# First value groups on half-split units with a third bank, gated rows turned before the memory head is folded, and a new order of the last heads' steps and of the split tables

**Profiler page.** One profiled execution on the slowest core, in us unless ns is written; L12 is line 12 of the kernel. 1 busy time (PEld: TensorE's weight loads), 2 busy tenths in 40 slices (PEclk: granted clock), 3 DMA queues, 4 the chain that ended last, 5 costly groups with the idle time before them and its releaser, 6 DMA issues.

```text
span 495.1 us, 7102 instructions; the slowest of 8 cores (489.0 to 495.1 us)
## 1 busy us (share of the span) xinstructions
PE 470.3 (95%) x2702; PEld 409.4 (83%) x2702; DVE 379.3 (77%) x510; ACT 305.5 (62%) x423; POOL 23.4 (5%) x16
## 2 busy tenths in 40 slices
PE   6999999999999999987999999998988999999993
PEld 3999889999889988777788888887877688888883
DVE  4687646662566537779889897999997889998885
ACT  3656364442445326557766975958885597778761
POOL 0000000000000010000004500020010000020000
PEclk9999999999999999988999999999998999999998
DMA  8998421241213225699999999898999999999601
GB/s 221 326 340 296 147 86 48 82 127 44 86 46 125 87 85 162 188 312 335 336 329 311 349 334 327 239 324 314 321 338 335 318 337 329 346 304 344 250 1 42
DMA packets 32022, 114.77 MB, mean 232 GB/s; under 512 B 3690, under 2 KB 4074, under 8 KB 31988
## 3 DMA queue, kind: packets, MB, share of 16 engines
q1 hardware_dynamic: 29668, 107.76, 65.8%
q10 hardware_dynamic: 2320, 6.56, 4.0%
HBM read 113.78 MB, written 0.52 MB: 231 GB/s over the span
## 4 chain that ended last, share of the span: by engine, by line
PE 85%; DVE 9%; issue 2%; ACT 2%; DMA 1%; ACTq 0%; SPq 0%; DVEq 0%
PE ps L492 25%; PE ps L493 24%; PE ps L494 24%; DVE low L474 4%; PE ps L762 2%; PE ps L813 2%; DMA raw<-w 1%; PE ps L499 1%; PE ps L702 1%; PE ps L701 1%; PE ps L852 1%; PE ps L1061 1%; PE ps L1150 1%; DVE memT L474 0%; ACT high L469 0%
## 5 line engine op out<-in xcount | busy, mean ns | idle before, releaser
L474 DVE TENSOR_TENSOR low<-raw,high 128x1024 fp32r<-128x1024 f32 x190 | 225.1, 1240 | 20.4 <-ACT high L469 20.2
L469 ACT ACTIVATE high<-raw 128x1024 fp32r<-128x1024 f32 x190 | 190.3, 1055 | 17.1 <-PE ps L494 14.3
L492 PE MATMUL ps<-high,rTh 128*128 128x512 f32 (+1 forms) x208 | 81.7, 393 | 2.9 <-DVE rTl L989 2.7
L494 PE MATMUL ps<-high,rTl 128*128 128x512 f32 (+1 forms) x208 | 80.3, 386 | 0.0
L493 PE MATMUL ps<-low,rTh 128*128 128x512 f32 (+1 forms) x208 | 80.2, 386 | 0.0
L492 PE MATMUL ps<-high,xTh 128*128 128x256 f32 (+1 forms) x208 | 61.7, 297 | 2.5 <-DVE low L474 2.5
L493 PE MATMUL ps<-low,xTh 128*128 128x256 f32 (+1 forms) x208 | 61.2, 294 | 0.0
L494 PE MATMUL ps<-high,xTl 128*128 128x256 f32 (+1 forms) x208 | 61.2, 294 | 0.0
L492 PEld LDWEIGHTS ps<-high,rTh 128*128 128x128 f32 x208 | 39.1, 188 | 10.9 <-DVE rTl L989 3.4
L494 PEld LDWEIGHTS ps<-high,rTl 128*128 128x128 f32 x208 | 39.1, 188 | 8.1
L493 PEld LDWEIGHTS ps<-low,rTh 128*128 128x128 f32 x208 | 39.2, 188 | 7.2
(11 more groups left out here) (129 smaller groups left out, 728.0 us busy)
## 6 DMA issues: line engine op xcount, KB each, us to landing
raw<-w SPq DMA_DIRECT2D x190, 512.0 KB, 14.4
B<-bias ACTq DMA_DIRECT2D x12, 512.0 KB, 3.3
raw<-xT SPq DMA_DIRECT2D x8, 512.0 KB, 11.6
raw<-memT SPq DMA_DIRECT2D x4, 512.0 KB, 9.9
wsT<-wsT SPq DMA_DIRECT2D x1, 768.0 KB, 8.8
X<-x SPq DMA_DIRECT2D x1, 512.0 KB, 5.8
out<-X SPq DMA_DIRECT2D x2, 256.0 KB, 2.0
folds<-folds ACTq DMA_DIRECT2D x1, 96.0 KB, 9.3
```

The costliest lines, as they stand in the source:

```text
L469: nc.scalar.activation(high, raws[RAW_SLOT[u]][:, :], ACT.Copy).then_inc(sem("unit_high"), 1)
L474: nc.vector.tensor_tensor(low, raws[RAW_SLOT[u]][:, :], high.bitcast(F32), ALU.subtract).then_inc(sem("unit_low"), 1)
L492: nc.tensor.matmul(dst, xh, wh, start=first, stop=False)
L494: return nc.tensor.matmul(dst, xl, wh, start=False, stop=last)
```

**Timings so far.**

| | us |
|---|---|
| median of the timed runs | 496.06 |
| fastest of them | 496.04 |
| the profiled execution, its own time | 496.93 |
| its span on the slowest core (core 3) | 495.1 |
| spans of all cores | 489.0 to 495.1 |
| TensorE busy on core 3 | 470.3 (95%) |
| VectorE busy | 379.3 (77%) |
| ScalarE busy | 305.5 (62%) |

**Computes.**

```python
for i in range(2):                                   # DEPTH
    mk, mv = split(mem @ w_mem_kv[i])                # 256 memory tokens, 4 heads of 64
    if i == 0:
        q, k, v, qm = split(x @ a_w_in)              # 12 heads of 64
        mix = dilated_attention(q, k, v)             # causal bands (128,1), (512,4), (2048,16)
    else:
        u, v, qm = split(x @ b_w_in)
        mix = gelu(u) * (W_s @ layer_norm(gelu(v)) + b_s)   # in chunks of 128 rows
    mo = softmax(qm @ mk.T / 8) @ mv                 # memory head
    x = layer_norm(ALPHA * x + concat(mix, mo) @ w_out[i])
    f = (silu(x @ w_gate[i]) * (x @ w_up[i])) @ w_down[i]   # d_ff = 2816
    x = layer_norm(ALPHA * x + f)
```

**Patch.** The two first units of the list become v 0 0 and x 0, followed by x 1 and v 0 1; SyncE still loads x 0 first. The splits of these four, and of x 2 and x 3, are made in halves of 512 columns, with counters of their own (`first_high`, `first_low`). TensorE starts with the first half of the sum over k of value groups 0 and 1, which needs v 0 0 alone, and adds the second half of both when v 0 1 is there; group 2 goes to bank 2. The zero matmuls ahead are three calls, not four.

In layer 0's attention, the scores of a head stand one value group later in the list. At the end, `("wo", 0, 0)` stands ahead of the scores of head 10, so that the scores of heads 10 and 11 follow one another, and `("wo", 0, 1)` ahead of fold 4. The copies of the filling memory groups out of PSUM become a step of their own (`fill`): for norm 0 behind the first gate tile, for norm 1 behind the first input tile.

In layer 1's mixer the gated rows are turned right behind the spatial product, ahead of the memory head's weighing (`A m1`); its output tiles 0 and 1 run between that weighing and the fold, and tiles 6 and 7 come after 2 and 3. A bank of the output product moves from 1 to 5. Both split tables are new from end to end, and with them the raw buffer of most units. No arithmetic is added, removed or changed.

```diff
-    units = [("x", 0), ("v", 0, 0), ("v", 0, 1)] + [("x", c) for c in range(1, KT)]
+    units = [("v", 0, 0), ("x", 0), ("x", 1), ("v", 0, 1)] + [("x", c) for c in range(2, KT)]
...
-OUT_ORDER = (6, 7, 0, 1, 2, 3, 4, 5)
+OUT_ORDER = ((6, 7, 0, 1, 2, 3, 4, 5), (0, 1, 2, 3, 6, 7, 4, 5))
...
+ATTENTION = (("k", 0, 0), ("qturn", 0), ("k", 0, 1), ("k", 1, 0), ("S", "m0"), ("k", 1, 1), ("v", 1, 0), ("T", "m0"), ("S", 0),
...
+             ("v", 2, 7), ("S", 9), ("k", 5, 0), ("T", 8), ("k", 5, 1), ("A", 8), ("T", 9), ("wo", 0, 6), ("wo", 0, 7),
+             ("A", 9), ("wo", 0, 0), ("S", 10), ("S", 11), ("wo", 0, 1), ("F", 4), ("T", 10), ("wo", 0, 2), ("wo", 0, 3),
+             ("A", 10), ("T", 11), ("wo", 0, 4), ("A", 11), ("F", 5), ("wo", 0, 5))
+
+SPATIAL = (("b", 0, 0), ("fill", 1), ("b", 1, 0), ("qturn", 1), ("b", 2, 0), ("S", "m1"), ("b", 2, 1), ("b", 3, 0),
+           ("T", "m1"), ("sgu",), ("sturn", 0), ("sturn", 1), ("sums",), ("A", "m1"), ("wo", 1, 0), ("wo", 1, 1), ("F", "m1"),
+           ("wo", 1, 2), ("wo", 1, 3), ("wo", 1, 6), ("wo", 1, 7), ("tail", 2))
...
-    s += [("wo", 0, 6), ("wo", 0, 7), ("A", 9), ("S", 10), ("wo", 0, 0), ("S", 11), ("F", 4), ("wo", 0, 1), ("T", 10),
-          ("wo", 0, 2), ("wo", 0, 3), ("A", 10), ("T", 11), ("wo", 0, 4), ("A", 11), ("F", 5), ("wo", 0, 5)]
...
-            s += [("b", 0, 0), ("b", 1, 0), ("qturn", 1), ("b", 2, 0), ("S", "m1"), ("b", 2, 1), ("b", 3, 0), ("T", "m1"), ("sgu",), ("A", "m1"),
-                  ("F", "m1"), ("wo", 1, 6), ("wo", 1, 7), ("sturn",)] + [("wo", 1, k) for k in OUT_ORDER[2:-TAIL]] + [("tail", 2)]
+            s += SPATIAL
...
-        s += [("xturn", 2 * L), ("g", L, 0), ("u", L, 0)]
+        s += [("xturn", 2 * L), ("g", L, 0)] + ([("fill", 0)] if L == 0 else []) + [("u", L, 0)]
...
-HIGHS_AT = (5, 0, 1, 0, 1, 0, 2, 2, 1, 0, 0, 1, 0, 3, 0, 0, 0, 1, 2, 0, 1, 0, 0, 4, 0, 0, 2, 0, 1, 0, 0, 0, 0, 1, 0, 0, 0,
+HIGHS_AT = (5, 1, 1, 1, 0, 1, 0, 3, 0, 0, 0, 3, 0, 0, 1, 0, 1, 0, 2, 0, 0, 0, 0, 2, 1, 4, 0, 0, 1, 0, 0, 0, 1, 0, 0, 0, 0,
...
+    OPENING = (("x", 0, 0), ("v", 0, 0), ("v", 0, 1), ("x", 1, 0), ("x", 0, 1), ("x", 1, 1), ("v", 1, 0), ("v", 1, 1))
+    OPENING = [(UNIT_OF[("x", i) if kind == "x" else ("v", 0, i)], h) for kind, i, h in OPENING]
+    HALVED = [UNIT_OF["v", 0, 0], UNIT_OF["v", 0, 1]] + [UNIT_OF["x", c] for c in range(4)]
...
+    def low_half(dve, u, h):
+        dve.wait_ge(*((sem("unit_high"), u + 1) if h else (sem("first_high"), FIRST_AT[u])))
+        high, low = split_into(u)
+        nc.vector.tensor_tensor(low[:, half(h)], raws[RAW_SLOT[u]][:, half(h)], high[:, half(h)].bitcast(F32),
+                                ALU.subtract).then_inc(sem("unit_low" if h else "first_low"), 1)
...
-        return bank(2 + g[2] if fills_norm(g) else GROUP_AT[g] % 2, n)
+        return bank(2 + g[2] if fills_norm(g) else 2 if g == ("v", 0, 2) else GROUP_AT[g] % 2, n)
...
     def group_pe(pe, g):
+        if g[:2] == ("v", 0) and g[2] < 4:
+            if g[2] == 0:
+                open_values_pe(pe, 0, range(4))
+                open_values_pe(pe, 1, range(4))
+            elif g[2] == 3:
+                pe.wait_ge(*group_out(GROUPS[GROUP_AT[g] - 2]))
+            open_values_pe(pe, g[2], range(4, KT) if g[2] < 2 else range(KT)).then_inc(sem("group_done"), 1)
+            return
...
-              ((4, 0, 512), (5, 512, 256), (7, 768, 256)), ((2, 0, 512), (3, 512, 256), (1, 768, 256)),
+              ((4, 0, 512), (5, 512, 256), (7, 768, 256)), ((2, 0, 512), (3, 512, 256), (5, 768, 256)),
...
+        for u in (1, 0):
+            load_unit(sp, u)
         for u, name in enumerate(UNITS):
-            load_unit(sp, u)
+            if u >= 2:
+                load_unit(sp, u)
...
-    AWAKE = {("v", 0, 0): (4, 7), ("T", "m1"): (2, 7), ("norm", 2): (5, 0)}
+    AWAKE = {("v", 0, 0): (3, 7), ("T", "m1"): (2, 7), ("norm", 2): (5, 0)}
```

More of the change, by code:

```diff
@@ L94, in step_list @@
[L94 to L99, removed]
[L101 to L102 removed]
+    s += ATTENTION
@@ L132, in tail_units @@
 def tail_units(i):
-    return [UNIT_OF["wo", 1, k] for k in OUT_ORDER[-TAIL:]] if i == 2 else [UNIT_OF["d", i // 2, k] for k in range(FF // P)[-TAIL:]]
+    return [UNIT_OF["wo", 1, k] for k in OUT_ORDER[1][-TAIL:]] if i == 2 else [UNIT_OF["d", i // 2, k] for k in range(FF // P)[-TAIL:]]
 def units_of(step):
@@ L440, in room_left, with half, high_half, first_ready @@
             engine.wait_ge(sem("unit_low"), last_in(name) + 1)
+    OPENING = (("x", 0, 0), ("v", 0, 0), ("v", 0, 1), ("x", 1, 0), ("x", 0, 1), ("x", 1, 1), ("v", 1, 0), ("v", 1, 1))
+    OPENING = [(UNIT_OF[("x", i) if kind == "x" else ("v", 0, i)], h) for kind, i, h in OPENING]
+    HALVED = [UNIT_OF["v", 0, 0], UNIT_OF["v", 0, 1]] + [UNIT_OF["x", c] for c in range(4)]
+    FIRST_AT = {u: i + 1 for i, u in enumerate([u for u, h in OPENING if not h] + [UNIT_OF["x", 2], UNIT_OF["x", 3]])}
+    def half(h):
+        return slice(512 * h, 512 * h + 512)
+    def high_half(act, u, h):
+        act.wait_ge(*landed(u))
+        high, _ = split_into(u)
+        nc.scalar.activation(high[:, half(h)], raws[RAW_SLOT[u]][:, half(h)], ACT.Copy).then_inc(sem("unit_high" if h else "first_high"), 1)
+    def low_half(dve, u, h):
[3 more added lines that the diff above has]
+                                ALU.subtract).then_inc(sem("unit_low" if h else "first_low"), 1)
+    def first_ready(pe, u):
+        pe.wait_ge(sem("first_low"), FIRST_AT[u])
     def load_unit(sp, u):
@@ L460, in split_act @@
     def split_act(act, u):
+        if u in HALVED:
+            for h in range(2):
+                high_half(act, u, h)
+            return
         act.wait_ge(*landed(u))
@@ L471, in split_dve @@
     def split_dve(dve, u):
+        if u in HALVED:
+            for h in range(2):
+                low_half(dve, u, h)
+            return
         dve.wait_ge(sem("unit_high"), u + 1)
@@ L509, in group_bank, with value_parts, open_values_pe @@
     def group_bank(g, n=512):
-        return bank(2 + g[2] if fills_norm(g) else GROUP_AT[g] % 2, n)
+        return bank(2 + g[2] if fills_norm(g) else 2 if g == ("v", 0, 2) else GROUP_AT[g] % 2, n)
     def fills_norm(g):
         return g[0] in ("mk", "mv") and g[1] == 1
-    def group_pe(pe, g):
+    def value_parts(u, k):
+        return part(u, k % 4 * M, M)
+    def open_values_pe(pe, c, ks):
+        for k in ks:
+            v, x = UNIT_OF["v", 0, k // 4], UNIT_OF["x", c]
+            if k % 4 == 0:
+                unit_ready(pe, x) if k else first_ready(pe, x)
+            if c == 0 and k % 2 == 0:
+                unit_ready(pe, v) if k % 4 else first_ready(pe, v)
+            mm = three(group_bank(("v", 0, c), M), xTh[:, c, k, :], xTl[:, c, k, :], *value_parts(v, k), k == 0, k == KT - 1)
+        return mm
+    def group_pe(pe, g):
+        if g[:2] == ("v", 0) and g[2] < 4:
[5 more added lines that the diff above has]
+            open_values_pe(pe, g[2], range(4, KT) if g[2] < 2 else range(KT)).then_inc(sem("group_done"), 1)
+            return
         if GROUP_AT[g] >= 2 and not fills_norm(g):
@@ L1163, in sgu_dve @@
             nc.vector.tensor_tensor(mixed[:, cs], gated[:, cs], ug[:, cs], ALU.mult).then_inc(sem("gated"), 1)
-    def sturn_pe(pe):
-        pe.wait_ge(sem("turned_low"), 2 * len(HEADS))
-        for i, (t0, n) in enumerate(((0, 4), (4, 2))):
-            pe.wait_ge(sem("gated"), i + 1)
-            for t in range(n):
-                mm = nc.tensor.transpose(bank(6 + i, P, t * P), mixed[:, (t0 + t) * P:(t0 + t) * P + P], ident[:, :])
-            mm.then_inc(sem("spatial_turned"), 1)
+    TURNS = ((0, 4), (4, 2))
@@ L1173, in spatial_bank, with sturn_pe @@
+    def sturn_pe(pe, i):
+        t0, n = TURNS[i]
+        if i == 0:
+            pe.wait_ge(sem("turned_low"), 2 * len(HEADS))
+        pe.wait_ge(sem("gated"), i + 1)
+        for t in range(n):
+            mm = nc.tensor.transpose(bank(6 + i, P, t * P), mixed[:, (t0 + t) * P:(t0 + t) * P + P], ident[:, :])
+        mm.then_inc(sem("spatial_turned"), 1)
     def spatial_bank(i):
         return bank(6 + i, (4 - 2 * i) * P).rearrange("p (t q) -> p t q", q=P)
-    def sturn_act(act):
-        for i, ts in enumerate((slice(0, 4), slice(4, 6))):
-            act.wait_ge(sem("spatial_turned"), i + 1)
-            nc.scalar.activation(mixTh[:, ts, :], spatial_bank(i), ACT.Copy).then_inc(sem("spatial_high"), 1)
```

75 lines of the change are left out of this document (47 added, 28 removed), and 45 rows, old and new, of tables (ATTENTION, HIGHS_AT, LOWS_AT).

**Forecast.** TensorE was taken as the bound nearly everywhere, with gains only where it waits for VectorE and the clock halves. Opening -1.0, last heads -2.0 and mixer -2.7 made -5.7 us: 496.06 to 490.4, range 486.5 to 496.0.

**Outcome.** The edit saved 1.2% of the run time.

The changed kernel takes 491.64 us (median), before 496.65 beside it. The ratio is 0.988, 95% interval 0.985 to 0.991, or 5.9 us less (4.5 to 7.4). The forecast was 490.4, 5.7 less. In a second comparison the ratio was 0.988 again (0.983 to 0.993).

The account below looks back on a forecast made before the run.

Parts of the forecast that it names:

- The opening (-1.0): Start of the kernel: half-unit splits let the first product start at 9.4 us, not 10.42; -1.0 us (-0.4 to -1.1).
- so no cost is entered: Opening: with one call of zeros less, idle time ahead of the first product stays about 2.46 us; cost 0.
- so TensorE does not outrun them: Opening: later halves follow each 0.6 to 0.7 us, against 12 matmuls of some 0.25 us, so TensorE never waits.
- The third bank, entered at 0: Opening, value group 2: no wait for a bank among the rows, so a third bank gains 0.
- a rival for it at 0.8: Opening: the third bank hides a copy out of PSUM, 0.8 us more gain, 489.6 us; chance 0.02.
- The last heads (-2.0): Layer 0's last heads through norm 0: adjacent scores cut VectorE's idle time from 3.64 to some 2.8; -2.0 us (0 to -3.5).
- The late maximum: Last heads: head 10's maximum starts one 1.22 us subtraction later, about 209.8, so head 11's scores wait 1.2 us longer.
- The rival that feared the clock: Last heads: head 11's scores wait longer, the clock falls, and the heads gain nothing; 492.4 us; chance 0.18.
- The mixer (-3.0): Layer 1's mixer: VectorE's wait ahead of `mixTl` and most other idle time go; 3.0 us, -2.7 after 0.3 taken back.
- The 0.3 taken back for `fill`: Layer 1's first input tile: copies behind one more split make the input tile late; 0.3 us lost.
- The feed-forward tables (0): Feed-forward: new split tables change nothing, since every unit is still split once and TensorE is full; 0 us.
- Rival (b): Whole kernel: all low-clock stretches and idle time go; 487.3 us; chance 0.12.

Follow-up runs that it names:

- changed_again: The changed kernel run once more, unaltered, for its scatter and as the measure for others: 490.7 us (490.4 to 492.6).
- awake4: The changed kernel with four calls of zero matmuls ahead of the first value group, as before the change: one time, 493.1 us.
- best2: The changed kernel with four calls of zeros at the start and zero or identity matmuls in TensorE's remaining waits, no other step moved: 489.4 us (488.5 to 491.4).
- best3: The changed kernel with zero or identity matmuls in TensorE's remaining waits and five calls of zeros at the start: 489.5 us, 0.9845 of before's time.
- before_awake: The kernel before the change with identity matmuls in TensorE's waits at the last heads and the folds, no step moved: 0.996 of before's time.
- fold_awake: The changed kernel with the memory head's fold back ahead of output tiles 0 and 1, identity matmuls ahead of gated turning and fold: 493.2 to 493.6 us.

**Why the prediction came out, and which steps failed.**

**The opening (-1.0): 0.7 at its own place, nothing at the end.** The first product came 0.7 us earlier (0.7 and 0.8 on the mean of eight cores), but by the copy of the last keys group nothing of it was left against before. It is lost in the opening itself: from the first memory group, at 32 to 38 us, to the keys copy every core of every profile takes 168.3 to 168.5 us, so the new order of the scores in layer 0 costs and gains nothing.

Two steps failed. The first is "so no cost is entered" for the call of zeros: the idle time ahead of the first product became 3.85 us and not 2.46 on the slowest core (on the mean 2.7 and 2.4 against 2.1 and 2.2), and a low stretch came on 7 of 8 cores where 2 or 3 had one. With the fourth call back, 4 of 16 cores have one, with a fifth none of 8, and the keys copy comes 0.35 and 0.7 us earlier. The second is "so TensorE does not outrun them". The step takes 0.25 us for a matmul at full speed, but 85 in 10.00 us are 0.12 each. Where the clock is full, TensorE does outrun the halves: of the 22 cores without a low stretch in the opening (changed, changed_again, awake4, best2, best3) 21 wait again for a later half. On core 4 of best2:

```profile
11.66 0.39 PE L524 MATMUL ps<-high,xTh 128*128 128x256 f32 x1 [1.26 <-DVE xTl L460]
...
13.56 0.36 PE L524 MATMUL ps<-high,xTh 128*128 128x256 f32 x1 [0.20 <-DVE low L460]
```

So even best3, without a low stretch, has the keys copy only 0.5 us earlier than the two profiles of before. How the loss divides between the clock and these waits stays open.

**The third bank, entered at 0, is worth 1.1 us.** It was read off a stretch behind the opening, where the old schedule ran. In the new one groups 0 and 1 end together, and without the bank TensorE waits 1.22 us for the copy of group 0. The Trainium skill's rule on rotating independent groups through different banks ("Perfetto Trace Analysis", section "Optimizing Tensor Performance") held: the sum had a rival for it at 0.8. What is shown is that the interleaving of the two groups needs the bank, not that the bank would have gained anything before.

**The last heads (-2.0): right in size by luck, wrong in mechanism.** The late maximum (209.63, forecast 209.8) and the longer wait of head 11's scores (1.72) came as told. From slowest core to slowest core VectorE's idle time fell from 3.64 to 2.75, as forecast, but core 2 of before had 2.79 in the old order: the fall is the clock's. Neither wait for an exponential went, and the idle 0.98 ahead of the first gate product, which the step let go, is 1.08. The gain of 2.8 on the slowest core is two low stretches that no longer come; before_awake has it with the old order. The rival that feared the clock had the right cause and the wrong sign.

**The mixer (-3.0): the right places, one engine missed.** VectorE's idle time, 21.32 - 17.90 = 3.4 us before, is 0.07 now, as the step says. The low stretch is gone on six of eight cores, on four in the second profile; the others take 17.9 to 18.0 us. The sum, -3.8, exceeds the term because VectorE also has 0.5 us less to do there. But the step gives the gain to the wait ahead of `mixTl`, with VectorE as the engine that counts. In fold_awake that wait is gone too, and only 0.4 of the order's 2.3 us has come: TensorE sets the end as long as the fold is not covered. The 0.3 taken back for `fill` did not show: from layer 1's first input product to the spatial product it is 23.5 us in both.

**The feed-forward tables (0)** held: 92.44 and 92.43 us. The +0.82 of layer 0 is a low stretch at 236.8, behind the waits of 0.65 and 1.08 us ahead of the first gate product; core 4, without one, has 125.7 us there.

So the opening missed by +1.0, the heads by -0.8, the stage up to the spatial product by +0.5, the mixer with what follows by -1.0: together -0.25, and that is why the sum came out. That they cancelled is luck. Rival (b) has a slip of its own: 487.3 is the lower end of the sum, while the row it names, 6.1 us less, makes 490.0.

**What to carry to other kernels.**

Compare the cores of one profile before costing a reordering: cores that run the same program and differ in clock show what a stage takes without the low clock, and so what a reordering can still win. A wait of TensorE that nothing can shorten may be filled with matmuls on constants; here that was worth some 1.2 us more on the changed kernel (489.5 against 490.7), without moving a step. When two groups are interleaved, look again at the bank behind them, for they end together.

**What the runs showed of the hardware.**

A wait of 0.7 to 2.5 us on TensorE was followed by 3.4 us at 1.2 GHz (in a few cases 6.8) on some cores and not on others in the same execution (the heads before: 6 of 8 cores, then 8 of 8). The wait of 1.72 us ahead of head 11's scores in the changed kernel was followed by none on any of 8 cores, in either of its profiles. With identity matmuls in the waits none followed behind the opening, on any of 8 cores, in before_awake, best2, best3 and fold_awake's mixer. The Trainium skill says that the matmul engine scales its power by its use and that matmuls should therefore run back to back ("Perfetto Trace Analysis", section "Matmul Optimizations"); these traces agree, and show that work of no use serves as well.
